# Input projection taken head by head, with the mixers' steps between its groups of products

**Profiler page.** The page is one execution under the profiler, slowest core; times in us unless marked ns, Lnnn a source line. Parts: engine busy times, 40 slices in busy tenths (PEclk is TensorE's granted clock), DMA queues, the critical chain, the costliest instruction groups (busy, mean ns, idle before and its releaser), DMA issues. The chain is left out here.

```text
span 3452.3 us, 50990 instructions
## 1 busy us (share of the span) xinstructions
PE 3180.3 (92%) x17340; PEld 2870.0 (83%) x17340; DVE 2674.3 (77%) x4843; ACT 1086.6 (31%) x1429; POOL 1019.8 (30%) x812
## 2 busy tenths in 40 slices
PE   7998567889968999999999999799999999999988
PEld 7998345779968999999999999787888888888877
DVE  3000785368888999999999998589999998999954
ACT  4111654221122232235555552222222222222242
POOL 0000000011105555544344446233333333333300
PEclk9999667989989999999999999899999999999999
DMA  3222321011149999999999999799999999999911
GB/s 119 90 90 92 118 77 56 20 28 41 28 122 305 280 290 291 284 296 322 326 326 326 326 325 352 280 341 335 353 354 351 363 352 341 362 364 346 350 57 55
DMA packets 407551, 822.91 MB, mean 238 GB/s; under 512 B 40736, under 2 KB 257712, under 8 KB 400048
## 3 DMA queue, kind: packets, MB, share of 16 engines
q0 software_dynamic: 110592, 402.70, 34.7%
q1 hardware_dynamic: 274992, 318.60, 29.5%
q10 hardware_dynamic: 21888, 100.67, 7.5%
HBM read 696.74 MB, written 125.12 MB: 238 GB/s over the span
## 5 line engine op out<-in xcount | busy, mean ns | idle before, releaser
L1352 POOL DMA_INDIRECT h<-in_peer_u,ga_rows x384 | 569.2, 1482 | 631.9 <-DVE ea_acc L1803 457.9
L255 PE MATMUL ea_pa<-rest_hi,ea_uhi 128*128 128x384 f32 x2048 | 699.1, 341 | 54.7 <-DVE ea_ulo L1668 51.8
L257 PE MATMUL ea_pa<-rest_hi,ea_ulo 128*128 128x384 f32 x2048 | 687.9, 336 | 0.0
L256 PE MATMUL ea_pa<-rest_lo,ea_uhi 128*128 128x384 f32 x2048 | 687.3, 336 | 0.0
L1352 POOL DMA_INDIRECT eo_ring<-in_peer_v,ga_rows x384 | 405.7, 1057 | 690.7 <-DVE h L2102 633.6
L2102 DVE SCALAR_TENSOR_TENSOR h<-eo_ring,eo_share,h 128x1024 f32<-128x1024 f32 x384 | 490.1, 1277 | 0.0
L1803 DVE CUSTOM_DVE_ANT_0 h<-h,plain 128x1024 f32<-128x1024 f32 x384 | 454.6, 1217 | 34.8 <-DMA h<-in_peer_u,ga_rows 34.7
L255 PEld LDWEIGHTS ea_pa<-rest_hi,ea_uhi 128*128 128x128 f32 x2048 | 386.6, 189 | 63.7 <-DVE ea_ulo L1668 27.0
L256 PEld LDWEIGHTS ea_pa<-rest_lo,ea_uhi 128*128 128x128 f32 x2048 | 387.1, 189 | 0.0
L257 PEld LDWEIGHTS ea_pa<-rest_hi,ea_ulo 128*128 128x128 f32 x2048 | 386.4, 189 | 0.0
L2038 ACT ACTIVATE eo_phi<-eo_prod 128x512 fp32r<-128x512 f32 x192 | 121.6, 633 | 762.3 <-DVE eo_prod L2076 744.6
(11 more groups left out here) (329 smaller groups left out, 6123.9 us busy)
## 6 DMA issues: line engine op xcount, KB each, us to landing
ea_raw<-in_peer_u SPq DMA_DIRECT2D x512, 128.0 KB, 6.7
region<-in_peer_v SPq DMA_DIRECT2D x128, 512.0 KB, 10.4
act_scratch<-ea_stage ACTq DMA_DIRECT2D x128, 384.0 KB, 6.6
w_scratch<-region ACTq DMA_DIRECT2D x24, 2048.0 KB, 9.7
region<-w_scratch SPq DMA_DIRECT2D x16, 1536.0 KB, 14.0
region<-act_scratch SPq DMA_DIRECT2D x16, 1536.0 KB, 17.9
eo_wt<-w_scratch SPq DMA_DIRECT2D x16, 1536.0 KB, 14.6
eo_at<-act_scratch SPq DMA_DIRECT2D x16, 1536.0 KB, 18.6
```

Source lines behind the costliest of these rows:

```text
L255: nc.tensor.matmul(out, w[0], x[0], start=first, stop=False)
L256: nc.tensor.matmul(out, w[0], x[1], start=False, stop=False)
L257: return nc.tensor.matmul(out, w[1], x[0], start=False, stop=last)
L1352: nc.gpsimd.indirect_dma_start(out=dst, out_offset=None, in_=table, in_offset=bass.IndirectOffsetOnAxis(ap=self.rows[:, m % GT, m // GT:m ...
```

**Old kernel.**

| | us |
|---|---|
| median of three runs | 3451.98 |
| time of the profiled execution | 3454.05 |
| its span | 3452.3 |
| input projection, first product to last | 29 to 335 |
| mixers, from the last product of the input projection to the last write into `cat` | 335 to 564 |
| output projection's products | 573 to 674 |
| experts and the rest | 674 to 3452 |

**Reference program.**

```python
u = rmsnorm(h, g_mix)
z = u @ w_in                                   # 1152 x 1024 @ 1024 x 3072
zq, zf, zi, zg, zx, zy = split(z, 6)           # 512 columns each
# group A, 4 heads of 128: gated linear recurrence, in chunks of 64 tokens
f = lb + (1 - lb) * sigmoid(zf);  k = 1 - f;  q = silu(zq);  cum = cumsum(log f)
att = where(mask, (q * exp(cum)) @ (k * exp(-cum)).T, 0)
o = att @ v + (q * exp(cum)) @ S
S = exp(last) * S + (k * exp(last - cum)).T @ v
oA = rmsnorm(o, g_hgrn_norm) * silu(zg)
# group B, 4 blocks of 128 channels: causal conv of width 4, then a gated linear recurrence
xc = conv_b + sum(xp[:, j:j + L] * conv_w[j] for j in range(4))
r = sigmoid(xc @ w_a + b_a);  i = sigmoid(xc @ w_x + b_x);  a = exp(-8 * r * softplus(-lam))
hB = scan(a, sqrt(1 - a * a) * i * xc);  oB = hB * gelu(zy)
h = h + concat(oA, oB) @ w_out                 # 1152 x 1024 @ 1024 x 1024
h = h + peer(rmsnorm(h, g_ffn))                # unchanged, most of the time
h = h + (p @ w_ple) * sigmoid(rmsnorm(h, g_ple) @ w_ple_gate)
```

**Patch.**

- The 24 blocks are taken head by head. A head has six blocks, in the order zf, zx, zv, zq, zg, zy (`COLUMNS`, `column_of`), so 18 groups of products (`HEAD`). All lists are unrolled; the loops are gone.
- `norm_and_project` and `mixers` become one function, `project_and_mix`. ScalarE copies each group's bank straight into the mixer tile that needs it (`z_out`). `z_stage`, `z_scratch` and the loads from it are gone.
- After the products of each group, TensorE and ScalarE run the mixer steps which their `steps` tables name for that place. TensorE's last two steps of a head (`outputs` at 18, `outputs_back` at 21) and ScalarE's (18, 19) run within the next head's groups. The fourth head's run after the last group.
- VectorE has one list per head, with the weights' remainder (`w_lo`) between its mixer steps. The mixer steps have the same operations as before, in another order.
- The bank of a group's products alternates between two banks after the first six groups. A group's products wait until the bank of the group two before has been copied out.
- Many mixer tiles share memory with `h` and with the norm's tiles. So `h` is loaded again from the inputs in the output projection (nine loads of 512 KB).
- `cat` is written to DRAM (`cat_scratch`), two parts of 576 KB for each head, and the output projection loads it back in three thirds of 1.5 MB on SP's queue: the first ahead of the first rows of `w_out`, the others behind the last row.

```diff
+ZF, ZX, ZV, ZQ, ZG, ZY = range(6)
+COLUMNS = {ZF: 1, ZX: 4, ZV: 2, ZQ: 0, ZG: 3, ZY: 5}
+PARTS = 6
+HEAD = PARTS * NN
+def column_of(b):
+    return b // PARTS + HA * COLUMNS[b % PARTS]
...
+        z_bank = lambda g: gps[:, 5 + g % 3 if g < HEAD // 3 else 6 + g % 2, 0:NW]
...
             @block.sync
-                load(1, 0)
-                store(0, 0, 3 * NN - 1)
...
+                def weights(b):
+                    if b < NB:
+                        e.wait_ge(wlo_done, b - 1)
+                        loads.load(e, b)
...
+                def store_hgrn(i):
+                    e.wait_ge(all_used, i + 1)
+                    e.dma_start(cat_dram[:, i], gs).then_inc(cat_a_out, 16)
...
+                e.wait_ge(consts, N_CONSTS)
+                load_rows(e, 0)
+                load_wg(e, 0)
+                for i in range(HA):
+                    weights(i * PARTS + 2)
+                    if i > 0:
+                        store_states(i - 1)
+                        store_rg(i - 1)
+                    load_s(e, i)
+                    weights(i * PARTS + 3)
+                    if i > 0:
+                        store_hgrn(i - 1)
+                    weights(i * PARTS + 4)
+                    if i + 1 < HA:
+                        load_rows(e, i + 1)
+                    weights(i * PARTS + 5)
+                    weights(i * PARTS + 6)
+                    if i + 1 < HA:
+                        load_wg(e, i + 1)
+                    weights(i * PARTS + 7)
...
             @block.scalar
+                steps = {4: forget, 5: logarithm, 6: decays, 9: gate_sigmoids, 10: gate_powers, 11: query,
+                         12: token_rows_back, 14: output_gate, 17: side_gate, 18: output_squares, 19: output_root}
...
+                for g in range(GROUPS):
+                    i, at = divmod(g, HEAD)
+                    z_out(g)
+                    if g == 2:
                         P.channels.scalar(e)
+                    if 4 <= g < 6:
+                        w_hi(g - 2, g + 1)
+                    elif g >= 6 and g % NN == NN - 1:
+                        w_hi(g // NN + 2, g + 1)
+                    if i > 0 and at + HEAD in steps:
+                        steps[at + HEAD](i - 1)
+                    if at in steps:
+                        steps[at](i)
...
+                def decays(i):
...
+                    e.wait_ge(cum_ready, i + 1)
+                    f(e1, sf, ACT.Exp).then_inc(exp_cum, 1)
+                    f(e2, sf, ACT.Exp, scale=-1.0).then_inc(exp_cum, 1)
+                    e.wait_ge(dl_ready, i + 1)
+                    f(e3, cum, ACT.Exp).then_inc(exp_dl, 1)
...
             @block.vector
+                for i in range(HA):
+                    w_lo(i * PARTS + 2)
+                    forget_and_scan(i)
+                    w_lo(i * PARTS + 3)
+                    convolution(i)
+                    keys(i)
+                    w_lo(i * PARTS + 4)
+                    recurrence_input(i)
+                    query(i)
+                    w_lo(i * PARTS + 5)
+                    recurrence(i)
+                    attention(i)
+                    output_gate(i)
+                    if i + 1 < HA:
+                        w_lo(i * PARTS + 6)
+                    state_chain(i)
+                    if i + 1 < HA:
+                        w_lo(i * PARTS + 7)
+                    side_output(i)
+                    output(i)
...
             @block.tensor
+                def gate_sums(i):
+                    if i > 0:
+                        e.wait_ge(all_used, i)
+                    e.wait_ge(in_wg, (i + 1) * 64)
+                    e.wait_ge(old_ready, i + 1)
+                    e.wait_ge(xc_ready, i + 1)
...
+                steps = {5: state_rows, 9: gate_sums, 12: values_and_keys, 14: attention, 15: chunk_states,
+                         18: outputs, 21: outputs_back}
...
+                for g in range(GROUPS):
+                    i, at = divmod(g, HEAD)
+                    b, n = block_of(g)
+                    e.wait_ge(wlo_done, b + 1)
+                    if g < len(FIRST):
...
+                    else:
+                        e.wait_ge(z_ready, g - 1)
+                        last = product(g, range(KC))
+                    last.then_inc(summed, 1)
+                    if i > 0 and at + HEAD in steps:
+                        steps[at + HEAD](i - 1)
+                    if at in steps:
+                        steps[at](i)
+                outputs(HA - 1)
+                outputs_back(HA - 1)
...
-def output_projection(P, cat):
+def output_projection(P, cat_dram):
...
+                def third(n):
+                    cols = slice(n * NW, (n + 1) * NW)
+                    e.dma_start(cat[:, :, cols], cat_dram[:, :, cols]).then_inc(cat_in[n], 16)
+                def row(k):
                     if k >= 2:
                         e.wait_ge(wlo_done, k - 1)
                     e.dma_start(raw[:, k % 2], w_v[:, k]).then_inc(w_in[k % 2], 16)
+                third(0)
+                row(0)
+                row(1)
+                for t in range(3):
+                    load_tokens(P, e, t)
+                for k in range(2, KC):
+                    row(k)
+                third(1)
+                for t in range(3, 6):
+                    load_tokens(P, e, t)
+                third(2)
+                for t in range(6, NT):
+                    load_tokens(P, e, t)
...
                 def c_hi(t):
+                    e.wait_ge(cat_in[t // 3], 16)
...
                 for t in range(NT):
+                    e.wait_ge(P.h_in[t // 3], 6 * 16)
                     e.wait_ge(summed, t + 1)
```

More of the change, by code:

```diff
@@ L370, in norm_and_project @@
[L370 to L375, removed]
+        sb = lambda n, shape, d=F32: ctx.enter_context(nc.sbuf_tensor(n, shape, d))
@@ L439, in evacuate @@
[L439 to L447, removed]
+                    f(tile_of(xhi, t), pt[:, t % 2], ACT.Copy).then_inc(xhi_done, 1)
@@ new lines, in token_rows_back @@
+                def token_rows_back(i):
+                    e.wait_ge(va_ready, i + 1)
+                    f(sf, sf, ACT.Sqrt).then_inc(sqrt_b, 1)
+                    if i > 0:
+                        e.wait_ge(o_sum, i)
+                        e.wait_ge(dss_ready, i)
+                    e.wait_ge(v_t, i + 1)
+                    f(vtok, ps_v, ACT.Copy).then_inc(v_tok, 1)
+                    e.wait_ge(qk_ready, i + 1)
+                    e.wait_ge(kdec_t, i + 1)
+                    f(kdtok[:], ps_kd, ACT.Copy).then_inc(kdec_tok, 1)
+                    e.wait_ge(v_tok, i + 1)
+                    for b in range(DB):
+                        last = f(vmask[:, b], vtok[:, NPT], ACT.Copy, scale=bmask[:, b:b + 1])
+                    last.then_inc(vmask_ready, 1)
@@ L963, in tail @@
+                    v.scalar_tensor_tensor(out=gs, in0=flat[:, 0:T], scalar=cur[:, GN:GN + 1], in1=gs,
                                            op0=ALU.mult, op1=ALU.mult).then_inc(all_used, 1)
-                head(0)
-                for i in range(4):
-                    main(i)
-                    if i + 1 < 4:
-                        head(i + 1)
-                    tail(i)
+                mean(0)
+                invert(0)
+                e.wait_ge(gain_in, 16)
+                for t in range(3):
+                    norm(t)
@@ new lines, in _ @@
+                mean(1)
+                for t in range(NT):
+                    x_lo(t)
+                    if t == 0:
+                        invert(1)
+                    if t == 3:
+                        invert(2)
+                    if t + 3 < NT:
+                        norm(t + 3)
+                    if t == 2:
+                        w_lo(0)
+                        mean(2)
+                    if t == 4:
+                        w_lo(1)
+                P.channels.vector(e)
+                e.wait_ge(consts, N_CONSTS)
@@ L1006, in _, with attention, chunk_states @@
                     last.then_inc(kdec_t, 1)
+                def attention(i):
+                    e.wait_ge(v_tok, i + 1)
+                    e.wait_ge(qk_ready, i + 1)
+                    for t in range(NT):
+                        cols = slice(t * 128, (t + 1) * 128)
+                        last = mm(ps_att[:, t], e2[:, cols], zq[:, cols], start=True, stop=True)
+                    last.then_inc(att_sum, 1)
+                def chunk_states(i):
                     e.wait_ge(att_ready, i + 1)
@@ L2470, in build @@
             weights = InputWeights(P, c)
-            norm_and_project(P, xhi, xlo, z_dram, weights)
-        with nc.sbuf_tensor("cat", [128, KC, T], F32) as cat:
-            mixers(P, z_dram, cat)
-            output_projection(P, cat)
+            project_and_mix(P, xhi, xlo, cat_dram, weights)
+        output_projection(P, cat_dram)
         with nc.sbuf_tensor("region", [128, REGION], F32) as region, ExitStack() as held:
```

779 lines of the change are left out of this document (357 added, 422 removed).

**Predicted.** The bound was TensorE's 237.7 us hole between large products, holding the mixers' three-engine chain. First output product from 572.74 to 447.8 gives 125.0, less 4 reserve: 121, so the median goes from 3451.98 to 3331; range 3316 to 3366.

**After the run.** Faster: a run takes 3.8% less time than it did.

| | before | after |
|---|---|---|
| median, us | 3452.39 (3449.32 to 3452.99) | 3320.3 (3317.43 to 3326.43) |
| ratio | 1 | 0.9621, interval 0.9605 to 0.9638 |
| the profiled execution, and its span | 3454.05, 3452.3 | 3326.43, 3324.7 |

132.1 us faster in the medians, 127.6 in the two profiled executions. The forecast was 121, with the time at 3331 and a range of 3316 to 3366.

What follows compares the result with a forecast made beforehand.

Steps and rivals of the forecast that it cites:

- TensorE's steps: TensorE's mixer work between the products of each head, at full clock: 22.8 us a head.
- The reserve: Set aside for waits and for changes between products and steps: 1 us a head, 4 us, subtracted from the gain.
- The layout: One head's work placed in time on its engines: 0.7 us of room at two places, 2.5 or more later.
- both tight places: Products at place 9, needing ScalarE's bank copy, and gate products, needing VectorE's convolution: 0.7 us of room each.
- The end: From the last head's outputs through store, block change, loads and weight splitting: first output product at 447.8 us.
- The clock did not fall in the outputs: Rival, outputs of each head: clock falls to 0.50, costing 29 us, time 3360; chance 0.27, wholly or in part.
- Bursts of transposes between products: Within the clock rival: transposes may not count as activity for the full clock; here bursts last 1 to 2.3 us.
- Products did not wait for ScalarE: Rival, place 9 or the gate products: waits of 2 to 6 us a head, time 3347; chance 0.19.
- The drain: Rule on ScalarE's table switches: about 1.38 us more each, exponentials 2.8 us later, 14 us in all.
- The weights came in time: Rival, SP's queue: block 3's and 4's weights late behind the previous head's stores, 3495 at 140 us a head; chance 0.02.
- the change only moves the chain: Rival, mixer steps in every head: the chain is not hidden, TensorE waits in each step; no separate chance given.
- a case of 0.27: The clock falling in the outputs, wholly or in part: time 3340 to 3368, chance 0.27.

Runs made afterwards that it cites:

- the last kernel: Against the kernel after: six earlier parts of `cat` and two weight rows fetched early, the last head's two parts written on chip; 3314.15 us, ratio 0.9605 to before.

**Why the prediction was right.**

**TensorE's steps.** 22.8 us a head were taken; 20.05 were measured, from the start of a step's first pass to the start of the product behind it: row 0.03 for 0.27, gates 3.58 for 3.7, transposes 1.88 for 2.3, scores 1.93 for 2.25, sums 3.40 for 4.0, outputs 8.33 for 9.1, back 0.90 for 1.15. Each was too large, because a burst's busy time in a row holds the tail of its last pass, which here overlaps with the next product. I knew of that overlap and let it pay for the changes between products and steps. These are there: the products stand at 4.23 us a group in the mean and at 4.18 where four groups run without a break. A head is 96.2 us (the distance between the outputs of the second and the third), for 97.9 in the sum. So the last input product ended at 411.5, and not at 415.95: 4.5 of the 11 us by which the gain was larger. Two errors stand behind this small one and partly cancel: the steps up to there were 71.0 us and not 80.95, and the products, taken as 306.0, took 311.5 with their seams.

**The reserve.** 4 us for seams and waits were subtracted and not needed, since no head waited. The layout itself held to 0.2 us at both tight places, and the runs with VectorE and ScalarE late show that both rooms were as small as they looked, and that each further microsecond is paid in every head.

**The end.** Outputs 8.5 for 9.1; from the last transpose of the unit to the last write 8.6 for 8.5 (419.80 to 428.43; in before 8.7 from the same start, 555.72; the 555.88 that the prediction took stands in no row). Store and change of block 4.2 for 3.8: SP's next load is issued 4.19 us behind the store. Load of the third and the row: `cat` is there 6.9 us behind its issue, the row at 440.8, 8.2 for 8.0. Row to first product 2.37 for 2.4. From the last write to the first output product 14.7 us, for 14.2 in the sum. The sum as a whole: 447.8 forecast, 443.2 measured.

**What is left of the difference.** 129.6 us at the first output product became 127.6 at the end of the span, and 132.1 between the medians. 121 were forecast: 4.5 came from TensorE's steps, 4 from the reserve, and the remaining 2 to 3 us are no more than the experts' stages vary. The two repeats of the kernel gained 123.0 and 124.7 us, so the 132.1 of the first set lie high, and with them the forecast of 121 is 2 to 4 us off.

**The rivals.** The clock did not fall in the outputs (1.00 in the stretch from 411.5 to 420). The reason given against this rival, that dense products stand in front and no idle time, fits the run with the outputs at 15: 3.5 us of idleness ahead of the same passes, and the same passes run at 0.50. The price I had given it, 5.2 a head, was low for that case: 6.5 were measured, while the 2.8 for the products behind were not lost at all. Bursts of transposes between products did not lower it either: the 18 of a head take 1.88 us at 1.00. Products did not wait for ScalarE. The drain that the Trainium skill, "ScalarE: Activation LUTs", section "What ACT_TABLE_LOAD costs", gives for a switch is not seen: in the last head a table load starts 0.02 us behind the work before it (351.41, behind 350.33 + 1.06), takes 1.28, and the logarithm follows at 352.70. Had there been one, it would have acted as ScalarE's 2.4 us of extra work did, which moved the output projection by 6.2 us. The weights came in time. That the change only moves the chain is ruled out by the waits: no head has one. The run that has all steps at one place shows what a bare chain costs: 3530.

**What the range was for.** The low end, 3316, was near: the median of the first set is 4 us above it. The high side, 3366, held a case of 0.27 that needs idle time ahead of the outputs, and the layout had shown 7 us of room there. By my own rows that rival deserved less.

**What to carry to other kernels.**

A chain across engines that is longer than its own work is covered best by work that is ready at any time. What it then costs is the bottleneck engine's own steps, counted from start to start, provided that every place where that engine reads another's result has room. Lay one period out on every engine, look for the smallest room and move nothing there: some 2.5 us a head too much on an engine that is half idle cost 6 to 12 us in all, and the order of two operations in a list cost 38. TensorE's idle time can cost twice, once as itself and once as the clock behind it: with waits of 1.9 us it did in half of the heads, with 3.5 us or more in all of them.

**What the runs showed of the hardware.**

- **The clock behind a wait amid dense work.** Waits of up to 1.7 us left it at 1.00 in all heads, waits of 1.9 us lowered it in two heads of four, waits of 3.5 us (outputs) and of 4.9 to 5.4 (gate products) in every head, with 6.5 us more for outputs that take 8.33 and 2.8 more for gate products that take 3.58. Once lowered, it came back by itself while TensorE stayed busy: in the run with the outputs at 15 some 10 us behind its fall in the first head and 13 to 14 in the others, at the outputs' last passes, so small passes too can end in the full clock. In the runs here it did not fall between the first products and the last outputs where no wait stood ahead.
- **The change of block** costs 1.2 us in the last kernel, which has no store to finish, from VectorE's last write to the first work of the next stage, and 4.2 when SP has a store of 576 KB to finish first. So of what looks like the price of a stage's end, 3 us are the store.
- **Rates.** The window with the six parts and two rows has 332 GB/s at a DMA share of 0.88, that of the hole in the kernel after 268 at 0.73, so most of the difference is time in which the DMA engines stood still. In stretches where they were full, the parts had 395 GB/s (413 to 419 us, share 0.99), the third of `cat` and what follows it 333 (434 to 439, share 1.01). Whether their forms account for that was not tried.
